# The down projection of a gated MLP in groups of two features instead of four

**Profiler page.** One profiled execution on the slowest core, in us unless ns is written; L12 is line 12 of the kernel. 1 busy time (PEld: TensorE's weight loads), 2 busy tenths in 40 slices (PEclk: granted clock), 3 DMA queues, 4 the chain that ended last, 5 costly groups with the idle time before them and its releaser, 6 DMA issues. The chain is left out here.

```text
span 2044.9 us, 30005 instructions
## 1 busy us (share of the span) xinstructions
PE 1985.2 (97%) x11870; PEld 1723.1 (84%) x11870; DVE 1246.2 (61%) x2086; ACT 817.2 (40%) x1324; POOL 422.6 (21%) x590
## 2 busy tenths in 40 slices
PE   9999989999998999999999999999999899999998
PEld 7889767997788888989889888799877898988986
DVE  5453664435458867677853467643454977768784
ACT  4222552435354433333443446243534533424342
POOL 3012121000133313223110123210012322313311
PEclk9999999999999999999999999999999999999999
DMA  5324144235735546445321211623484464545441
GB/s 176 126 70 160 52 155 140 93 119 197 271 86 127 112 108 149 104 114 134 104 79 63 83 42 47 229 107 124 153 316 111 97 141 114 134 102 136 93 145 56
DMA packets 161052, 254.01 MB, mean 124 GB/s; under 512 B 9123, under 2 KB 99535, under 8 KB 160846
## 3 DMA queue, kind: packets, MB, share of 16 engines
q1 hardware_dynamic: 91234, 148.00, 21.3%
q0 software_dynamic: 69680, 104.08, 21.1%
HBM read 235.11 MB, written 18.24 MB: 124 GB/s over the span
## 5 line engine op out<-in xcount | busy, mean ns | idle before, releaser
L2329 DVE TENSOR_TENSOR w_lo<-raw,w_hi 128x1024 fp32r<-128x1024 f32 x177 | 212.9, 1217 | 234.4 <-ACT w_hi L1712 230.9
L897 PE MATMUL bank<-w_hi,hT_lo 128*128 128x512 f32 x720 | 290.4, 403 | 1.2 <-DVE hT_lo L2388 0.7
L899 PE MATMUL bank<-w_hi,hT_hi 128*128 128x512 f32 x720 | 281.7, 391 | 0.0
L898 PE MATMUL bank<-w_lo,hT_hi 128*128 128x512 f32 x720 | 281.1, 390 | 0.0
L897 PE MATMUL bank<-hT_hi,w_lo 128*128 128x320 f32 (+2 forms) x800 | 249.6, 312 | 5.4 <-DVE af L2866 4.6
L899 PE MATMUL bank<-hT_hi,w_hi 128*128 128x320 f32 (+2 forms) x800 | 247.5, 309 | 0.0
L898 PE MATMUL bank<-hT_lo,w_hi 128*128 128x320 f32 (+2 forms) x800 | 247.4, 309 | 0.0
L1712 ACT ACTIVATE w_hi<-raw 128x1024 fp32r<-128x1024 f32 x177 | 182.6, 1051 | 151.8 <-DMA raw<-w_ffn_down 76.8
L1709 ACT ACTIVATE w_hi<-raw 128x1024 fp32r<-128x1024 f32 x132 | 137.1, 1053 | 257.2 <-DMA raw<-w_ffn_up 132.1
L2321 DVE TENSOR_TENSOR w_lo<-raw,w_hi 128x1024 fp32r<-128x1024 f32 x132 | 160.0, 1218 | 68.5 <-ACT w_hi L1709 68.4
L2402 DVE TENSOR_TENSOR x<-x,bank 128x512 f32<-128x512 f32 x160 | 109.5, 684 | 131.0 <-PE bank L899 130.5
(11 more groups left out here) (440 smaller groups left out, 4158.7 us busy)
## 6 DMA issues: line engine op xcount, KB each, us to landing
raw<-w_ffn_gate SPq DMA_DIRECT2D x44, 512.0 KB, 5.2
raw<-w_ffn_up SPq DMA_DIRECT2D x44, 512.0 KB, 7.0
raw<-w_ffn_down SPq DMA_DIRECT2D x22, 1024.0 KB, 6.7
kcX<-cache_mem_k POOLq DMA_DIRECT2D x16, 1024.0 KB, 6.3
vcX<-cache_mem_v POOLq DMA_DIRECT2D x16, 1024.0 KB, 5.9
raw<-w_in_even SPq DMA_DIRECT2D x13, 1024.0 KB, 5.6
raw<-w_in_odd SPq DMA_DIRECT2D x12, 1024.0 KB, 5.1
sumN<-w_ffn_gate POOLq DMA_DIRECT2D x40, 256.0 KB, 4.1
```

The source lines that it names most:

```text
L897: pe.matmul(out, wl, xh, start=first, stop=False)
L898: pe.matmul(out, wh, xl, start=False, stop=False)
L899: return pe.matmul(out, wh, xh, start=False, stop=last)
L2329: dve.tensor_tensor(w_lo[:, s, 0:n], raw[:, q % 2, UNIT * i:UNIT * i + n], flat(w_hi[:, s, 0:n]), ALU.subtract).then_inc(*lo_made.mark(c, u))
```

**Starting point.**

| what | value |
|---|---|
| time, median of 3 runs | 2047.44 us (2047.1 to 2047.58) |
| the profiled execution, its own time | 2046.7 us |
| its span in the trace | 2044.9 us |
| TensorE matmul (PE) busy | 1985.2 us, 97% |
| VectorE (DVE) busy | 1246.2 us, 61% |
| ScalarE (ACT) busy | 817.2 us, 40% |
| GpSimd (POOL) busy | 422.6 us, 21% |
| moved by DMA | 254.01 MB, mean 124 GB/s |
| granted TensorE clock | 0.995 of full speed |

**Reference program.**

```python
def conv_ffn(h, prev, w_gate, w_up, conv_w, conv_b, w_down):
    """Gated MLP: gelu(causal depthwise conv(h W_gate)) * (h W_up) -> W_down."""
    t = h.shape[1]
    g = h @ w_gate
    gp = jnp.concatenate([prev.astype(g.dtype), g], axis=1)
    c = conv_b
    for j in range(CONV_W):
        c = c + conv_w[j] * gp[:, j:j + t]
    y = (jax.nn.gelu(c) * (h @ w_up)) @ w_down
    return y, gp[:, t:]
```

**Modification.** The groups of the down projection become pairs of features, except the last, which keeps four. Group g holds features 2g and 2g+1; there are ten groups per layer instead of six (2, 4, 4, 4, 4, 4 before). The order becomes gu0, gu1, dn0, gu2, dn1, gu3, dn2, ..., gu8, dn7, gu9, gu10, dn8, dn9. It was gu0, gu1, dn0, gu2, gu3, dn1, ..., gu6, gu7, dn3, gu8, gu9, gu10, dn4, dn5.

```diff
-FG = 4
...
-GROUPS = (FT + FG - 1) // FG
-SHORT = FT - FG * (GROUPS - 1)
+GROUPS = FT // 2 - 1
 
 
 def group_start(g):
-    return SHORT + FG * (g - 1) if g else 0
-
-
-def group_pairs(g):
-
-    return range(group_start(g) // 2, group_start(g + 1) // 2)
+    return 2 * g
+
+
+def group_size(g):
+    return 4 if g == GROUPS - 1 else 2
 
 
 def group_of(f):
-    return (f - SHORT) // FG + 1 if f >= SHORT else 0
+    return min(f // 2, GROUPS - 1)
 
 
 FFN_PLAN = [("gu", 0), ("gu", 1), ("dn", 0)]
 for _g in range(1, GROUPS - 2):
-    FFN_PLAN += [("gu", 2 * _g), ("gu", 2 * _g + 1), ("dn", _g)]
-FFN_PLAN += [("gu", FT // 2 - 3), ("gu", FT // 2 - 2), ("gu", FT // 2 - 1), ("dn", GROUPS - 2), ("dn", GROUPS - 1)]
+    FFN_PLAN += [("gu", _g + 1), ("dn", _g)]
+FFN_PLAN += [("gu", FT // 2 - 2), ("gu", FT // 2 - 1), ("dn", GROUPS - 2), ("dn", GROUPS - 1)]
...
     if c[0] == "dn":
-        return FG if c[2] else SHORT
+        return group_size(c[2])
```

**After the run.** The edit cost 4.0% of the run time.

The kernel with the change takes 2131.22 us (median of 4 runs, 2124.76 to 2136.36) against 2047.51 us before on the same chip (4 runs): a ratio of 1.0405, 95% interval 1.0385 to 1.0425. It is slower by about 84 us. The profiled execution has a span of 2129.0 us, 84.1 us more than the 2044.9 us of before.

A forecast was written before the change was run, and what follows sets the result against it. TensorE, busy 97% of the span, was taken to bound the MLP stages. From 2047.4 us, 84 us of new stands less 16 us of removed waits gave 2115 us, range 2055 to 2175.

The forecast's parts named there:

- the conv taps slip by 7.4 us: VectorE in two-feature stretches: load 7.0, high part 1.05, low part 1.22 us end at 672.9, so taps start about 7.4 us later.
- TensorE would stand 6 us in each of 14 stretches, 84 us: MLP down stretches, seven per layer: last products' banks and additions wait behind the taps, so TensorE stands about 6 us each.
- free banks absorb 1.4 us of the slip: TensorE in each short stretch: free banks were to take up about 1.4 us of the taps' delay.
- the matrix work as unchanged: TensorE's matmuls: the prediction called the matrix work unchanged and added no time for it.
- 16 us of old waits would go: TensorE between successive gate-and-up chunks: about 16 us credited from 22.0 us of waits for VectorE draining banks, both layers.
- the rows named: TensorE's waits in the gp, p1g and af rows, 22.0 us in both layers, from which about 16 us was credited.
- the largest row: The gp row of TensorE's waits, 11.7 us, part of the 22.0 us from which about 16 us was credited.
- more additions leave VectorE less room: VectorE: 40 more additions into x per layer at 0.69 us; a down bank takes 1.36 us, half of 2.72.
- The way to the other side: Load early enough, taps do not slip, VectorE keeps up, only removed waits count: 2031 us; faster by over 0.2% given 0.13.

**Why the prediction was right.**

The main cause of the measured 84 us: with short down stretches, the load of the second half of the next chunk's weights cannot start until the stretch's own second weight unit has been split (they share a half of the staging buffer), and VectorE's program waits for that load ahead of the conv taps. VectorE stood 6.8 us there on average in each of 14 stretches, TensorE's banks were freed later by it, TensorE stood (77.1 us more in sum), and its clock fell behind the stands. Asking for that part later, and nothing else altered, took the kernel from 2131.2 to 2022.4 us.

- That VectorE would stand for this load and the conv taps slip by 7.4 us: right, a little low. From the end of the second unit's split to the taps it was 9.9 us on average over the 14 stretches, against 1.9 in the one short stretch of before, a slip of 8.0 us. With that split moved ahead of four other operations, so that the load started earlier, the idle time fell to 3.0 us and the kernel to 2077.7 us. Of the 3.7 us won per stretch about 2.2 are the earlier start and about 1.5 a shorter load, so the load's duration counts as well as its start.
- That TensorE would stand 6 us in each of 14 stretches, 84 us: the mechanism was right, the size a little high. The waits for the gate's last bank and for the additions rose by 56.2 + 20.9 = 77.1 us, 5.5 us a stretch. The prediction let free banks absorb 1.4 us of the slip, a figure that no row shows; 8.0 less 5.5 makes 2.5 us. Two errors thus cancelled in part, a slip taken too small and an absorption taken too small.
- Left out of the sum: the clock. The prediction took the matrix work as unchanged and gave its time no term, but matmul time grew by 28.6 us, because behind a stand such as the one of 3.48 us the granted clock was 0.50 for the next 5.85 us.
- That 16 us of old waits would go: 20.2 us went, of which only 10.0 lay in the rows named. The step that failed is the credit given to the largest row, 11.7 us of TensorE waiting for VectorE's drain of a chunk's first products into gp: it is 11.7 us after too, one stand in the first chunk of each layer, which the change does not touch. In its place went 7.3 us behind the low parts of weights and 2.9 us of another drain, which the prediction had not counted. That the total came near is chance.
- That more additions leave VectorE less room was told as a side effect, and it is one: with the additions cut to 16 columns in those stretches the kernel still took 2108.4 us, 22.9 us less.
- The way to the other side that was named, 2031 us if the taps do not slip, exists, but not in this kernel: it needs the request for that weight in another place, and the kernel with it there measured 2022.4 us.

The forecast of 2115 us was 16 us low. Against it stand 28.6 us of matmul time that were not counted; the standing was 6.9 us less than forecast, and 4.2 us more of old waits went: 28.6 - 6.9 - 4.2 = 17.5 us, which leaves about 1 us unplaced.

**What to carry to other kernels.**

With a ring of two staging buffers, a change of the chunks' sizes changes whose release each load waits for; follow each load to the split that frees its half, and to the place in every in-order program that first asks for it. An engine that works in program order stands for the first late thing in its list, needed or not: put the request for data of the next chunk behind the work that frees banks of this one. And count a repeated stand of TensorE with the clock it loses: here 28.6 us of matmul time on top of 77.1 us of waits.

The Trainium skill, page "PSUM — Partial Sum Buffer", section "Engine vs sequencer instructions", states that the queues of VectorE and ScalarE are strictly first in, first out. The trace agrees, with VectorE idle for 7.11 us ahead of the split of a weight, and behind it taps that do not read this weight.

**What the runs showed of the hardware.**

The loss of clock went with the long stands for the gate's last bank. With 56.2 us of them the mean granted clock of the run was 0.978; with the additions made cheap, 55.6 us of them were left and it was 0.977; with one split moved earlier, 9.4 us, it was 0.989; with the request moved later there were none and it was 0.993, against 0.995 before. The shorter stands behind the additions tell less: cutting them from 21.8 to 6.4 us left the clock where it was. The drops did not need the longest stands: behind one of 2.29 us, at 1872.4 us, nine matmuls ran at a granted clock of 0.50. In the stretch looked at, the same kind of matmul starts 0.43 us apart behind the stand and 0.22 us ahead of it.

The load of a half of the staging buffer does not take the same time everywhere. From issue to the start of the low part it was 6.9 to 10.8 us over the 14 stretches of the kernel after, with 1 MB moved each time.
